# Moving preparation work for a state-space layer between slabs of a weight stream: fewer idle steps, one more pause, no guard at a phase boundary

## The diff under test

The two `yield`s without work ahead of `c_compact` are taken out. `b_power` pauses for one more slab after a piece as long as fewer than `down_slab - 22` slabs are used. The guard that held `s5_angle` still around the start of the down projection (`at["use"]` equal to `down_slab - 1` or `down_slab`) is taken out. `s5_sines` runs one group per slab in place of two.

```diff
@@ s5_tables
         for i in range(5):
             emit("s5_columns", i, x3_all)
             yield
-        yield
-        yield
         emit("c_compact")
         yield
         for k in range(3):
@@ s5_tables
             for i in range(6):
                 emit("b_power", k, i)
                 yield
+                if at["use"] < down_slab - 22:
+                    yield
         for g in range(4):
             for i in range(6):
                 emit("s5_angle", g, i)
                 if i % 2:
                     yield
-                while at["use"] in (down_slab - 1, down_slab):
-                    yield
         while at["use"] < sine_slab:
             yield
         for g in range(4):
             emit("s5_sines", g)
-            if g % 2:
-                yield
+            yield
         while at["use"] < dead_slab:
             yield
```

## The computation

```python
def swiglu(h, w_gate, w_up, w_down):          # 1024 -> 2816 -> 1024
    return (jax.nn.silu(h @ w_gate) * (h @ w_up)) @ w_down

def s5_mixer(h, ...):                         # 64 groups, state 64
    dt = jnp.exp(log_dt)[:, None]
    mag = jnp.exp(lam_re * dt)
    a_re, a_im = mag * jnp.cos(lam_im * dt), mag * jnp.sin(lam_im * dt)
    z_re, z_im = ...                          # (a - 1) / lambda
    bb = z * b                                # complex; then powers of a times b and c
    ...                                       # scan over time with a, read out with c

def second_block(x, ...):
    for i in range(2):
        h = rmsnorm(x, mix_pre_gain[i])
        m = fox_mixer(h, ...) if i == 0 else s5_mixer(h, ...)
        x = x + rmsnorm(m, mix_post_gain[i])
        h = rmsnorm(x, ffn_pre_gain[i])
        x = x + rmsnorm(swiglu(h, ...), ffn_post_gain[i])
    return x
```

## Where the time went without the edit

| what | value |
|---|---|
| time, median of 3 runs | 1186.48 us (1186.47 to 1186.51) |
| time of the profiled execution | 1186.47 us |
| its span in the trace | 1184.7 us |
| PE (TensorE) busy | 1121.8 us, 95% |
| DVE (VectorE) busy | 786.6 us, 66% |
| ACT (ScalarE) busy | 597.5 us, 50% |
| POOL (GpSimd) busy | 121.2 us, 10% |
| chain that ended last | PE 77%, DVE 12%, ACT 7% |
| PE busy in 700 to 796 us | 96.00 of 96.00 us, granted clock 1.00 |

### Profiler output for the unedited kernel

One profiled execution on the slowest core, in us unless ns is written; L12 is line 12 of the kernel. 1 busy time (PEld: TensorE's weight loads), 2 busy tenths in 40 slices (PEclk: granted clock), 3 DMA queues, 4 the chain that ended last, 5 costly groups with the idle time before them and its releaser, 6 DMA issues.

```text
span 1184.7 us, 18357 instructions
## 1 busy us (share of the span) xinstructions
PE 1121.8 (95%) x7620; PEld 918.1 (78%) x7620; DVE 786.6 (66%) x1255; ACT 597.5 (50%) x927; POOL 121.2 (10%) x122
## 2 busy tenths in 40 slices
PE   7898799999999999999998999999998799999997
PEld 5766678787888888888777787878877677888786
DVE  5747774749667676556666896887568858455643
ACT  6465233244555655357554764445663267345441
POOL 0304160600000000000000000012105400000000
PEclk9899899999999999999999999999999899999999
DMA  8432112124565555455423564555541245555551
GB/s 307 163 115 93 54 55 73 55 90 142 160 205 186 179 170 185 160 180 195 142 90 106 218 199 155 193 186 188 163 158 38 74 144 175 186 188 180 193 193 56
DMA packets 49668, 177.50 MB, mean 150 GB/s; under 512 B 5648, under 2 KB 6288, under 8 KB 49328
## 3 DMA queue, kind: packets, MB, share of 16 engines
q1 hardware_dynamic: 49584, 176.32, 44.8%
HBM read 175.25 MB, written 1.05 MB: 149 GB/s over the span
## 4 chain that ended last, share of the span: by engine, by line
PE 77%; DVE 12%; ACT 7%; issue 2%; POOL 1%; DMA 1%; SPq 0%; DVEq 0%; ACTq 0%
PE wps L2661 21%; PE wps L2662 21%; PE wps L2663 21%; PE tps L2650 4%; DVE wlo L1795 3%; ACT whi L1399 2%; DVE bt L2415 1%; PE tps L2891 1%; PE tps L2896 1%; DVE bt L2426 1%; PE tps L2707 1%; PE tps L3071 1%; DMA x<-in_x 1%; PE tps L2868 1%; PE tps L2835 1%
## 5 line engine op out<-in xcount | busy, mean ns | idle before, releaser
L1795 DVE TENSOR_TENSOR wlo<-raw,whi 128x1024 fp32r<-128x1024 f32 (+1 forms) x322 | 391.2, 1236 | 178.4 <-ACT whi L1399 177.1
L2661 PE MATMUL wps<-whi,a_hi 128*128 128x512 f32 (+1 forms) x1008 | 403.7, 401 | 10.4 <-DVE a_lo L2432 4.2
L2662 PE MATMUL wps<-whi,a_lo 128*128 128x512 f32 (+1 forms) x1008 | 394.4, 391 | 0.0
L2663 PE MATMUL wps<-wlo,a_hi 128*128 128x512 f32 (+1 forms) x1008 | 394.1, 391 | 0.0
L1399 ACT ACTIVATE whi<-raw 128x1024 fp32r<-128x1024 f32 (+1 forms) x322 | 325.2, 1050 | 44.9 <-PE wps L2663 42.6
L2661 PEld LDWEIGHTS wps<-whi,a_hi 128*128 128x128 f32 x1008 | 191.6, 190 | 54.8 <-issue 10.5
L2663 PEld LDWEIGHTS wps<-wlo,a_hi 128*128 128x128 f32 x1008 | 191.2, 190 | 40.1
L2662 PEld LDWEIGHTS wps<-whi,a_lo 128*128 128x128 f32 x1008 | 191.6, 190 | 36.2
L2661 PE MATMUL wps<-whi,f_hi 128*128 128x512 f32 x264 | 104.9, 397 | 0.0
L2663 PE MATMUL wps<-wlo,f_hi 128*128 128x512 f32 x264 | 104.4, 395 | 0.0
L2662 PE MATMUL wps<-whi,f_lo 128*128 128x512 f32 x264 | 104.4, 395 | 0.0
(11 more groups left out here) (412 smaller groups left out, 1251.5 us busy)
## 6 DMA issues: line engine op xcount, KB each, us to landing
raw<-in_w_dn SPq DMA_DIRECT2D x22, 512.0 KB, 3.3
raw<-in_w_0dn SPq DMA_DIRECT2D x22, 512.0 KB, 3.2
raw<-in_w_1dn SPq DMA_DIRECT2D x22, 512.0 KB, 3.3
raw<-in_w_ua SPq DMA_DIRECT2D x20, 512.0 KB, 3.4
raw<-in_w_ub SPq DMA_DIRECT2D x20, 512.0 KB, 3.4
raw<-in_w_0ug SPq DMA_DIRECT2D x20, 512.0 KB, 3.4
raw<-in_w_0uu SPq DMA_DIRECT2D x20, 512.0 KB, 3.3
raw<-in_w_1ug SPq DMA_DIRECT2D x20, 512.0 KB, 3.3
```

The costliest lines, as they stand in the source:

```text
L1795: V.tensor_tensor(t.wlo[n % NR][:, 0:w], t.raw[n % NR][:, 0:w], t.whi[n % NH][:, 0:w].bitcast(F32), ALU.subtract).then_inc(m.done(s.dve_lo ...
L2661: T.matmul(o, xh, wh, start=first, stop=False)
L2662: T.matmul(o, xl, wh, start=False, stop=False)
L2663: mm = T.matmul(o, xh, wl, start=False, stop=last)
```

## Timing with the edit

The kernel now needs 0.77% more time.

The change makes the kernel slower by 8.5 us, or 0.7%: 1195.01 us (median of 6, 1191.57 to 1197.01) against 1186.49 us (median of 6, 1186.04 to 1187.08). The ratio, which rests on all recorded executions and not on these two medians, is 1.0077 with a 95% interval of 1.0055 to 1.0099. The executions lie further apart than before. Of all 18 recorded ones of the changed kernel (median 1195.7 us) the fastest took 1189.85 us at a mean granted clock of 0.983 and the slowest 1201.86 us at 0.975.

A forecast was written before the change was run, and what follows sets the result against it. TensorE, busy without a gap from 700 to 796 us, was taken to bound the stretch. Stalls of 1.5 + 0.3 + 2.0 = 3.8 us, less a little for overlap, gave 1190.0 us, range 1187.4 to 1191.8.

The forecast's parts named there:

- overlap of the two: Sum of the stalls near 690 and 798 us: a little taken off the 3.8 us, giving 1190.0 us.
- First place: Near 690 us: early c_compact on ScalarE delays the splits, 1.5 us of stall, plus 0.3 us for c_power pairs on VectorE.
- Second place: Near 798 us: angle group 1 ahead of the last gate_up on VectorE, gate_up starting near 798.3, 2.0 us of stall.
- the price of an idle microsecond: Stalls near 690 and 798 us: each entered the sum by its length, 1.5 + 0.3 + 2.0 = 3.8 us.
- no later stage would add anything: Behind both stalls: no later stage is bound by anything but slabs; no size given.
- The way to the other side: At 796 to 830 us: freed slabs and spread sines take waits out, both collisions absorbed, 1185.9 us; no chance of its own.
- the lead of two slabs: Part of the 1185.9 us case: the two-slab lead absorbs both collisions, near 690 and 798 us.

## Looking back

### Why the prediction of 1190.0 us had the two waits right and came out 5 us short

The main cause of the measured 8.5 us is two new waits of TensorE, and the lower clock. The compaction of C now stands ahead of a slab's rounding on ScalarE, near 690 us, and a group of angles stands ahead of the last `gate_up` on VectorE, near 798 us. The two waits delay the kernel by 4.4 us. The lower clock directly behind the longer one adds 1.5 us. Both are shown by experiments. The remaining 2.6 us of the median are not shown in full: what three profiles of the changed kernel show beyond the two places is between nothing and 4 us, most of it lower clock in stretches whose code the change does not touch. The forecast of 3.5 us was 0.9 us short on the waits and had nothing for the other two terms, 1.5 and 2.6 us.

All delays here are read between the starts of the same ScalarE instructions, at 678 and 882 us of the kernel before, in two profiles. That leaves out what varies ahead of them and behind them.

- The forecast said that TensorE bounds the stretch and has no slack at two places: right. With the early compaction alone left in, TensorE waited 1.9 us near 690 us, and the schedule was 2.11 us later. With the early angles alone left in, it waited 3.1 us near 798 us, and the schedule was 3.69 us later. Together that is 5.80 of the 5.95 us that the changed kernel shows there. The forecast took off 0.3 us for overlap of the two, and there was none.
- First place, forecast as 1.5 us of stall and 0.3 us behind it: measured 2.1 us, with the wait of 1.9 us in one piece. The rounding of the slab began at 687.80 in place of 686.03 because 2.1 us of compaction stood ahead of it on ScalarE. That the rest `wlo` was ready at 690.1, the very time forecast, is luck: this profile ran 0.38 us ahead of the one before, so `wlo` was 1.9 us late and not 1.5.
- Second place, forecast as 2.0 us: the delay alone is 4.41 - 2.11 = 2.3 us, by the kernel in which extra products keep TensorE busy in both waits (4.41 us late) and the one with the first place alone (2.11 us). The queue ahead of `gate_up` was as forecast, with GpSimd's step at 2.2 us and the absolute value at 1.5 us where 2.0 and 1.3 were put in.
- The step that failed is the price of an idle microsecond: the sum counted each wait by its length, at full clock. Behind the wait of 3.1 us the granted clock was 0.55 from 802 to 805 us, that is mostly the lower level of 1.2 GHz. When 8 and 12 extra products kept TensorE busy through the two waits, the clock stayed at 1.00 and the schedule was 1.5 us earlier, with the same work on VectorE. With only the longer wait filled, the lower clock came once behind the shorter one and cost 1.4 us there. The Trainium skill, "TensorE: Matmul & The Clock Gate", Part 1: The HAM clock gate, says that the array's clock depends on how busy the engine has lately been, and that the watching is "free-running" and is not reset when a kernel starts, so that the point of a transition varies. The traces agree: the same wait of 1.9 us was followed by the lower clock in one profile of five, the wait of 3.1 us in four of four.
- The forecast also took it that no later stage would add anything. Between 828 and 882 us this holds (53.47 us before and after). In the S5 part it does not hold in every execution. A group of 256 small matmuls there took 7.37 us in two of three profiles of the changed kernel, as in the kernel before, and 11.98 us in the third, at a granted clock of 0.50 from 895 to 905 us with TensorE busy throughout. That profile has 4.0 us more in the S5 part. Over 18 executions of the changed kernel the time rose from 1189.85 to 1201.86 us as the mean clock fell from 0.983 to 0.975. The range of 1187.4 to 1191.8 us held no term for this.
- That the kernel merely gets later does not explain these further microseconds. The kernel before with 28 extra products, 5.1 us later at the same point but never idle for it, took 5.8 us more, with its clock as before in five of six executions. The changed kernel beside it took 9.9 us more. The two overlap (1188.27 to 1195.26 and 1189.31 to 1197.63 us), but five of six executions of the one are below 1193.5 us and five of six of the other above it.
- The way to the other side, in which the freed slabs and the spread sines take waits out, did not come: nothing was won at any landmark up to 882 us. Nor did the lead of two slabs absorb either wait.

What stays open is why the longer stretch at the lower clock in the S5 part, whose code and waits are the same, comes in some executions and not in others, and whether it comes more often in the changed kernel. The lower mean clock speaks for that (0.977 to 0.979 in five of six executions of one series, where the kernel before had 0.983 to 0.986), but with both waits filled an execution at 0.980 took only 1191.74 us, and few executions were profiled. With the early compaction alone left in, the one profile had it (3.9 us), and with both waits filled the one profile did not. So it is not shown that the earlier waits bring it about. The kernels with one place each also had the lower clock near 245 us, ahead of anything that the change touches, and lost some 3.1 us by it. That part of the scatter is not the change's.

### What to carry to other kernels

Ahead of each phase boundary, find on the helper engines' timelines the piece that the bounding engine waits for, and count what a moved piece puts in front of it in the queue, the waits for a third engine inside it included. An engine that is idle for a third of the span can still have 0 to 0.8 us of slack at that one spot. Price an idle stretch of TensorE of 2 to 3 us at its length, less the wait that was there before, and, as a second case, at 1.5 us more for the clock behind it. Widen the range by the clock's own scatter, which here was 4 us in a single stretch. To tell a change from that scatter, compare the starts of the same instructions on both sides of the changed stretch: with one place left in they gave 2.1 us where the medians gave 5.6.

### What the runs showed of the hardware

The same 256 matmuls of 32 rows and 64 columns, with TensorE busy throughout in the records and the same wait of 0.83 us ahead of them, took 7.37 us in one profile and 11.98 us in another of the same kernel, where the granted clock was 0.50 from 895 to 905 us. And extra products whose results nobody reads, put where TensorE would idle, kept the clock at 1.00 and cost no time that could be seen: with 20 of them the kernel took 1191.63 us where the changed kernel beside it took 1196.33.
